# A two-layer mixer and mixture-of-experts trunk on one core: shorter reciprocal roots, the router's products ahead of the shared expert's, and narrow experts' rows gathered as half rows over 128 partitions

## The diff under test

1. `roots` works on one column, on two for attention's norms, on four for the key norm (`RH`), and on `nt * RH` for the call that took 16 (16 in layer 0, 8 in layer 1).
2. The shared expert's three matrices land on a semaphore of their own, `sh_in`, which PE waits for; DVE's `ffn_norm` no longer does.
3. PE's order in the router stage is changed, and ACT's with it: logits come before most of the shared expert's products, `shared_gate_up` alternates between banks 5 and 2, and half of the `shared_down` calls stand after the tables.
4. DVE sorts three rounds instead of eight before it announces the order (the 16 wide experts and the first three narrow ones); the other five rounds stand later. SP waits for the full order before it loads expert 2. `token_gates` stands after the index tables.
5. A narrow expert's rows are gathered as 128 half rows of 2 KB, by a new table `gi_half` (twice the row number, plus one on partitions 64 to 127), into 128 partitions; PE turns them in four blocks of 128 x 128 instead of eight, into one bank, and ACT's copy reads them from there.
6. The last semaphore `x_done` is replaced by `y_used`.

```diff
-                pe.wait_ge(ms["in"], seen(ms["in"], 16 * (5 + 2 * (len(tiles_of(l)) // 2))))
+                pe.wait_ge(ms["in"], seen(ms["in"], 16 * (2 + 2 * (len(tiles_of(l)) // 2))))
...
-                    if i >= 1:
-                        pe.wait_ge(ms["shg_ready"], shared + i)
+                    if i == 0:
+                        pe.wait_ge(ms["sh_in"], seen(ms["sh_in"], 48))
+                    elif i == 1:
+                        pe.wait_ge(y_used, y_before + nt - 1)
+                    else:
+                        pe.wait_ge(ms["shg_ready"], shared + i - 1)
...
                 h_turn(0)
+                h_turn(1)
                 logits(0)
-                h_turn(1)
                 logits(1)
-                shared_gate_up(0)
                 if nt > 2:
                     h_turn(2)
+                    shared_gate_up(0)
+                    h_turn(3)
                     logits(2)
+                    logits(3)
                     shared_gate_up(1)
-                    h_turn(3)
-                    logits(3)
+                    shared_gate_up(2)
                     shared_down(0)
-                    shared_gate_up(2)
                     positions()
+                    shared_gate_up(3)
                     shared_down(1)
-                    shared_gate_up(3)
-                    shared_down(2)
                 else:
+                    shared_gate_up(0)
+                    positions()
                     shared_gate_up(1)
-                    positions()
                     shared_down(0)
                 for i in range(nt):
                     table_step(i)
-                shared_down(nt - 1)
+                for i in range(nt // 2, nt):
+                    shared_down(i)
...
                         pe.wait_ge(S.g_in[j], m)
-                        turn_tile(gx[:, j, :], 0).then_inc(S.gT_sum, 1)
+                        if j == 0:
+                            turn_tile(gx[:, j, :], 0).then_inc(S.gT_sum, 1)
+                            return
+                        for k in range(KD // 2):
+                            last = tr(pb[:, 0, k * P:(k + 1) * P], gx[:, j, k * P:(k + 1) * P], ident)
+                        last.then_inc(S.gT_sum, 1)
...
-                        dve.wait_ge(ms["in"], seen(ms["in"], 16 * (5 + 2 * (nt // 2))))
+                        dve.wait_ge(ms["in"], seen(ms["in"], 16 * (2 + 2 * (nt // 2))))
...
-                for n in range(MANY // 8):
+                for n in range(MANY // 8 + 1):
                     eight(n, key_left if n else key)
...
                 for i in range(nt):
+                    if i == 2:
+                        sort_rest(range(MANY // 8 + 1, 6))
                     if i >= 2:
                         dve.wait_ge(ms["tab_sum"], seen(ms["tab_sum"]))
                     slots_of(i).then_inc(ms["onehot_ready"], 1)
                 dve.wait_ge(ms["onehot_ready"], sent(ms["onehot_ready"], nt))
-                token_gates()
+                sort_rest(range(6 if nt > 2 else MANY // 8 + 1, E // 8))
                 dve.wait_ge(ms["tab_sum"], seen(ms["tab_sum"], 2))
                 index_tables(step).then_inc(ms["index_ready"], 1)
+                token_gates()
                 end_phase(dve, "dve")
...
-            def roots(n, cols=8):
+            def roots(n, cols=1):
...
-                        rows = CAP if j == 0 else FEW
-                        nc.gpsimd.tensor_copy(idx_now[:, j:j + 1], gi[:, bass.ds(expert(e), 1)]).then_inc(S.gather_idx, 1)
+                        nc.gpsimd.tensor_copy(idx_now[:, j:j + 1], (gi if j == 0 else gi_half)[:, bass.ds(expert(e), 1)]).then_inc(S.gather_idx, 1)
...
-                        nc.gpsimd.indirect_dma_start(gx[0:rows, j, :], None, h_dram, bass.IndirectOffsetOnAxis(ap=idx_now[0:rows, j:j + 1], axis=0),
-                                                     bounds_check=NT * P - 1, oob_is_err=False).then_inc(S.g_in[j], 16)
+                        if j == 0:
+                            nc.gpsimd.indirect_dma_start(gx[:, j, :], None, h_dram, bass.IndirectOffsetOnAxis(ap=idx_now[:, j:j + 1], axis=0),
+                                                         bounds_check=NT * P - 1, oob_is_err=False).then_inc(S.g_in[j], 16)
+                        else:
+                            nc.gpsimd.indirect_dma_start(gx[:, j, 0:512], None, h_dram.rearrange("n (a d) -> (n a) d", a=2),
+                                                         bass.IndirectOffsetOnAxis(ap=idx_now[:, j:j + 1], axis=0),
+                                                         bounds_check=2 * NT * P - 1, oob_is_err=False).then_inc(S.g_in[j], 16)
```

More of the change, by code:

```diff
@@ L409, in trunk_kernel @@
         si_half = r.take(E, U32)
+        gi_half = r.take(E, U32)
         order = r.take(E, I32)
@@ L798, in _ @@
                     for i in range(NL):
-                        sp.wait_ge(x_done, i + 1)
+                        sp.wait_ge(y_used, sum(len(tiles_of(a)) for a in range(DEPTH)) + i + 1)
                         sp.dma_start(out[0, i * P:(i + 1) * P, :], x[:, i, :]).then_inc(ms["out_done"], 16)
@@ L1687, in turned @@
                         else:
[L1688 removed]
+                            last = ac(gT_few[:, j % 2].rearrange("p (f k) t -> p f k t", f=2), pb[:, 0, :].rearrange("p (k f t) -> p f k t", f=2, t=FEW), ACT.Copy)
                         last.then_inc(S.gT_ready, 1)
@@ L2331, in _ @@
                     if i == 0:
-                        roots(1)
+                        roots(1, RH)
                     for lv in range(2, 6):
```

79 lines of the change are left out of this document (39 added, 40 removed).

## The computation

```
def moe_ffn(h, p):
    T, D = h.shape
    scores = jax.nn.sigmoid((h @ p['router_w']).astype(jnp.float32))
    ...
    _, expert_idx = lax.top_k(jnp.where(expert_mask, sel, -jnp.inf), TOP_K)
    gate = jnp.take_along_axis(scores, expert_idx, axis=1)
    gate = gate / jnp.sum(gate, -1, keepdims=True) * ROUTED_SCALE
    ...
    def expert_block(acc, blk):
        tok, g, e = blk
        yb = swiglu(h_pad[tok], p['exp_w_gate'][e], p['exp_w_up'][e], p['exp_w_down'][e])
        return acc.at[tok].add(yb.astype(jnp.float32) * g[:, None]), None
    ...
    shared = swiglu(h, p['sh_w_gate'], p['sh_w_up'], p['sh_w_down'])
    return (acc[:T] + shared.astype(jnp.float32)).astype(h.dtype)
```

## Baseline

| what | value |
|---|---|
| median of 3 runs | 2409.51 us (2408.89 to 2410.64) |
| the profiled execution, its own time | 2411.02 us |
| its span in the trace | 2409.2 us, mean granted PE clock 0.921 |
| busy | PE 2023.9 us (84%), DVE 777.3 us, ACT 370.6 us, POOL 431.8 us |
| chain that ended last | PE 51%, DMA 30% (of it the experts' weights 26%), DVE 9%, ACT 4%, issue 3%, POOL 1% |
| moved by DMA | 569.64 MB, of them 37.82 MB by POOL's indirect transfers |

### Profiler output for the unedited kernel

One profiled execution on the slowest core, in us unless ns is written; L12 is line 12 of the kernel. 1 busy time (PEld: TensorE's weight loads), 2 busy tenths in 40 slices (PEclk: granted clock), 3 DMA queues, 4 the chain that ended last, 5 costly groups with the idle time before them and its releaser, 6 DMA issues.

```text
span 2409.2 us, 41595 instructions
## 1 busy us (share of the span) xinstructions
PE 2023.9 (84%) x16203; PEld 1170.3 (49%) x16203; DVE 777.3 (32%) x1639; ACT 370.6 (15%) x798; POOL 431.8 (18%) x601
## 2 busy tenths in 40 slices
PE   5997987888899888989884989788669998999992
PEld 3444666654464444444442456566435444444540
DVE  4102556654631111111113824565451111111114
ACT  0102322311101101111010123222101111111110
POOL 0001001112112222222221110111112222222221
PEclk8999989998979999999997999899779999999996
DMA  9882010012169999999995620000349999999983
GB/s 379 326 321 89 1 45 3 12 37 118 67 244 374 388 386 389 370 366 366 366 394 226 226 89 17 30 3 15 125 184 349 401 389 378 375 372 396 367 336 139
DMA packets 138174, 569.64 MB, mean 236 GB/s; under 512 B 26784, under 2 KB 37136, under 8 KB 104129
## 3 DMA queue, kind: packets, MB, share of 16 engines
q1 hardware_dynamic: 113472, 530.03, 57.2%
q0 software_dynamic: 24576, 37.82, 4.6%
HBM read 567.66 MB, written 46.22 MB: 255 GB/s over the span
## 4 chain that ended last, share of the span: by engine, by line
PE 51%; DMA 30%; DVE 9%; ACT 4%; issue 3%; SPq 2%; POOL 1%; POOLq 0%; DVEq 0%; ACTq 0%; PEldq 0%
DMA arena<-in_exp_w_up_dram 26%; PE pb L1351 11%; PE pb L871 7%; PE pb L1370 3%; PE pb L848 2%; PE pb L1354 2%; PE pb L1051 2%; PE pb L813 2%; PE pb L1271 2%; PE pb L936 1%; PE pb L902 1%; DMA arena<-in_ada_w_dram 1%; PE pb L1126 1%; PE pb L947 1%; PE pb L1004 1%
## 5 line engine op out<-in xcount | busy, mean ns | idle before, releaser
L1354 PE MATMUL pb<-arena 128*64 128x256 f32 x3072 | 353.8, 381 | 16.7 <-DMA arena<-in_exp_w_up_dram 16.1
L1351 PE MATMUL pb<-arena 128*128 128x512 f32 x512 | 261.9, 669 | 83.1 <-DMA arena<-in_exp_w_up_dram 80.6
L1354 PEld LDWEIGHTS pb<-arena 128*64 128x64 f32 x3072 | 215.5, 134 | 137.2 <-issue 39.9
L2275 DVE TENSOR_TENSOR arena<-arena,pb 128x128 f32<-128x128 f32 (+1 forms) x128 | 41.4, 323 | 674.2 <-ACT arena L1700 674.2
L1351 PEld LDWEIGHTS pb<-arena 128*128 128x128 f32 x512 | 106.4, 213 | 218.5 <-issue 213.7
L848 PE MATMUL pb<-arena 128*128 128x128 f32 x1136 | 158.2, 284 | 63.4 <-DVE arena L1741 54.1
L871 PE MATMUL pb<-arena 128*128 128x464 f32 (+3 forms) x480 | 187.2, 548 | 3.4 <-ACT arena L1437 3.4
L848 PEld LDWEIGHTS pb<-arena 128*128 128x128 f32 x1136 | 129.1, 144 | 124.8 <-issue 70.3
L1370 PE MATMUL pb<-arena 128*64 128x512 f32 x768 | 186.0, 604 | 1.6 <-DVE arena L2281 1.6
L1700 ACT ACTIVATE arena<-pb 128x128 f32<-128x128 f32 (+1 forms) x128 | 39.4, 308 | 936.6 <-PE pb L1354 559.0
L2320 POOL TENSOR_TENSOR arena<-arena 128x8 f32<-128x8 f32 (+1 forms) x42 | 71.4, 1701 | 566.5 <-DVE arena L1732 302.2
(11 more groups left out here) (299 smaller groups left out, 2626.5 us busy)
## 6 DMA issues: line engine op xcount, KB each, us to landing
arena<-in_exp_w_gate_dram SPq DMA_DIRECT2D x128, 1024.0 KB, 11.4
arena<-in_exp_w_up_dram SPq DMA_DIRECT2D x128, 1024.0 KB, 24.7
arena<-in_exp_w_down_dram SPq DMA_DIRECT2D x128, 1024.0 KB, 20.6
arena<-in_ada_w_dram SPq DMA_DIRECT2D x40, 1024.0 KB, 8.0
arena<-y_rows SPq DMA_DIRECT2D x36, 512.0 KB, 6.9
arena<-mod_rows SPq DMA_DIRECT2D x17, 512.0 KB, 6.7
arena<-in_ada_w_dram SPq DMA_DIRECT2D x4, 2048.0 KB, 15.6
arena<-in_w_in_dram SPq DMA_DIRECT2D x4, 1920.0 KB, 16.1
```

Source lines behind the costliest of these rows:

```text
L1351: last = mm(pb[:, 2 + j % 2, :], gT[:, j % 2, k, :], ring_gu[:, j, :, k, :], start=(k == 0), stop=(k == KD - 1))
L1354: last = mm(pb[f * FEW:(f + 1) * FEW, 2 + j % 2, 0:FF], gT_few[:, j % 2, k, :], ring_gu[:, j, :, k, f * P:(f + 1) * P], start=(k == 0), st ...
```

## Timing with the edit

New time over old: 0.9596, so faster.

The changed kernel is faster: the ratio of its time to the time before is 0.9596, 95% interval 0.956 to 0.9632, in the first runs (2304.8 to 2318.76 us beside 2408.31 to 2410.64), and 0.9598 (0.9572 to 0.9625) and 0.961 (0.9592 to 0.9627) when it was run again (e1 and e10 below). That is 97 us, where I had predicted 75 (2335 us, range 2305 to 2374). The direction and the range held; the size is 22 us too small, and comes out where the second rival ("more of the loss goes", 2312) stood.

What follows compares the result with a forecast made beforehand. The stream of weights was taken to set the walk; 7.4 + 9.5 + 20.0 + 4 + 34 = 75 us would take the median from 2409.5 to 2335 us. Range 2305 to 2374, the forecast's own 2320 to 2352.

Steps and rivals of the forecast that it cites:

- more of the loss goes: Second rival, 12%: half rows also even out the sixteen engines, halving the loss per group in the walks; 97 us, 2312.
- the walk's rate: Both layers' walks over the experts: half rows on 128 partitions end the weight stream's dips behind narrow gathers; 34 us.
- three shorter turns: Walks' start and end: shorter turns of narrow experts save 0.5 us at the start, 1.5 at the end; 4 us in all.
- Roots: Outside the two router stages: roots on fewer columns shorten the chain in attention, output projection, combine and end; 7.4 us.
- Router stage of layer 0: Logits and index tables come earlier, PE's two down products then hold the first turn: 693.15 to 683.7, 9.5 us.
- Router stage of layer 1: Earlier logits, positions and tables; the gather lands at 1782 and the first turn moves from 1801.95 to 1782, 20.0 us.
- The gathers stay as slow: Rival, 25%: the walk's dips come from reading scattered DRAM rows, not from the partitions; only 41 us come, 2369.
- Half rows cost more: Rival, 5%: narrow gathers have twice the descriptors; at 0.6 us more per gather the kernel is slower, 2426.
- lost to everything: Walks: upper bound from bytes at 415 GB/s, 4.0 and 3.5 us a group lost, 112 us over 15 groups each.

Runs made afterwards that it cites:

- e1: The changed kernel itself, run again for an undisturbed profile, against the kernel before: 2310.9 us, ratio 0.9598.
- e10: The changed kernel once more, on another chip, against the kernel before: 2318.82 us, ratio 0.961.
- e6: e2 with the narrow gather's 64 whole rows landing on partitions 32 to 95 instead of 0 to 63: 2336.38 us, 0.97 to the kernel before.
- e7: e2 with each narrow gather as two transfers of 64 half rows, both onto partitions 0 to 63: 2359.38 us, 0.9796 to the kernel before.
- e5: e2 with narrow gathers of 128 whole rows, partitions 64 to 127 receiving the same rows again: 2349.31 us, 0.9755 to the kernel before.
- e2: The changed kernel with the narrow gather of before (64 whole rows, 64 partitions, eight blocks to turn): 2368.95 us, 0.9854 to the kernel before.
- e3: The kernel before with only the narrow gather as 128 half rows and its four-block turn: 2354.49 us, ratio 0.9792.
- e4: The changed kernel, but PE turns each narrow expert's four blocks twice: 2314.78 us, 0.9626 to the kernel before.
- e8: The kernel before with only the shorter roots: 2391.65 us, ratio 0.9931.
- e11: e2 once more, on another chip, as base for the cut rows: 2364.05 us, 0.9818 to the kernel before.
- e12: e7 once more, beside its own base e11: 2358.35 us, 0.978 to the kernel before.
- e9: The changed kernel with each expert's slots dealt out over the partitions: 2348.54 us, 0.9742 to the kernel before; the changed kernel took 2318.82 on that chip.

## Looking back

### Why the prediction was right, and where it was short

The span by stretches, both profiles at clock 0.921; the starts are those of the wide experts' products:

| stretch | before | after | gain | predicted |
|---|---|---|---|---|
| start to the first wide expert, layer 0 | 696.32 | 682.74 | 13.6 | 2.05 + 9.5 + 0.5 |
| its 15 groups | 561.52 | 525.72 | 35.8 | 25 |
| end of that walk and combine | 126.56 | 120.61 | 6.0 | 2.2 + 1.5 |
| layer 1's attention and mixer | 313.76 | 319.17 | -5.4 | 0.95 |
| its router stage | 106.97 | 87.07 | 19.9 | 20.0 + 0.5 |
| its 15 groups | 523.87 | 510.19 | 13.7 | 9 |
| last wide expert to the end | 80.2 | 73.4 | 6.8 | 2.2 + 1.5 |
| sum | | | 90.3 | 75 |

**The step that failed** is the sizing of the walk's rate: "I take 0.55 and, since other stretches of layer 1 dip less, 0.2, for the 45 gathers", 34 us; the groups gained 49.5. The mechanism was the named one as far as it went: where the rows land sets the rate (e6), not their size (e7) or number (e5), and no other part of the change touches it (e2, e3). Why the place does so is open beyond what e6 says. The size came from one dip of three windows, less what a wide gather loses. Over all 38 narrow gathers the dip is wider: the ten rates above, before and after, differ by 315 GB/s x us in all, 0.77 us of stream at 410 GB/s per gather, times 45 = 35 us. The loss lay also in the two us at the issue itself, outside the three that I read; these are among the ten windows above (373 and 379 GB/s before, 419 and 406 now). In layer 1 the same sum gives 0.26 us, 12 us in all. A smaller part is PE's: three shorter turns a group save 3.3 us in the first groups of layer 0 and 2.8 in layer 1 (e4), where I had 0.5 each.

**Roots.** Right per piece. Outside the router stages I counted 7.4 us. The combine of layer 0 gained 6.0 where I had two roots and the shorter turns: all four tiles' roots lie on its path. e8, with the roots alone, shows it: from the last wide expert to the combine's last root it takes 122.1 us (1252.67 to 1374.77) instead of 126.6.

**Router stage of layer 0.** 13.5 us, where I had 9.5. The 2.05 us of the roots ahead of it are not to be seen (its first turn is at 585.96, not 583.1), but up to there the profiles of the same code differ by more: the root just ahead of that turn starts at 583.4 before, at 584.2 in e1, at 577.4 in e11 and at 585.3 in e12. And yet the positions are at 629.67, 2.4 earlier than 634.1 less 2.05: PE was through with its two shared products and the down product sooner than I had it, and DVE's wait is 1.7 instead of 3.3 us; the two down products behind the tables took 13.0 us and not 14 to 16, at a clock of 0.80 for the stage instead of 0.77. What I named as the bound, PE and the stage's end, not the gather, is so.

**Router stage of layer 1.** 19.9 against 20.0, and the distance 84.75 against 84. Here the gather does set the first turn (4.19 us of waiting), as predicted.

**What was given back.** Attention and mixer of layer 1 are 5.4 us longer, though PE's work there is unchanged and POOL's roots are shorter. Windows from the walk's last wide expert, from the combine's last root, and from the mixer's first key norm root, before and after:
```profile
1257.84:1384.40 126.56, 89.79 (x328) 44.69 (x329) 67.86 (x75) 10.08 (x17) 18.41 (x19) 0.82 0.63 237
1384.40:1509.23 124.83, 107.02 (x476) 70.47 (x475) 44.50 (x113) 35.56 (x89) 9.13 (x6) 0.93 0.19 63
1509.23:1698.16 188.93, 151.81 (x3510) 117.89 (x3508) 109.71 (x233) 48.27 (x110) 26.59 (x20) 0.93 0.05 18
```
```profile
1208.46:1329.07 120.61, 86.30 (x312) 42.40 (x313) 67.90 (x75) 10.07 (x17) 11.88 (x21) 0.83 0.67 253
1329.07:1456.98 127.91, 111.05 (x481) 72.86 (x480) 44.55 (x113) 35.52 (x89) 4.29 (x6) 0.92 0.20 61
1456.98:1648.24 191.26, 155.46 (x3508) 121.54 (x3507) 109.44 (x233) 47.62 (x110) 24.09 (x20) 0.89 0.05 17
```
PE does the same in the second and the third window and is busy 4.0 and 3.7 us longer, at a granted clock of 0.92 and 0.89 instead of 0.93 and 0.93. In e4, at 0.93 in the third window, it takes 188.8 us again. The whole stretch from layer 0's last wide expert to layer 1's first is 526.8 us at a mean clock of 0.866 in e1, 524.0 at 0.878 in e4 and 523.1 at 0.885 in e2. The clock differs from execution to execution, and it is the likely home, not a shown one, of the 7 us between these 90 and the 97 of the medians: the executions of e1 at 0.927 to 0.932 are 9 to 18 us shorter than the profiled one at 0.921.

**The last wait.** 5.1 of the 6.8 us at the end are SP's wait for PE's queue. It is 5.3 us in before, e2, e6, e8 and e11, and 0.2 in e1, e3, e4, e5, e7, e9, e10 and e12, the same in both runs of a kernel (read from this wait or from the length between the last output transfers and the end). It follows neither the gather's form nor PE's code (e2 and e5 differ in one size on POOL). No term of mine had it, and its cause stays open; it is a piece of luck of the changed kernel.

**Rivals.** "The gathers stay as slow" is out by e2 and e3. "Half rows cost more" is out by e7 and by the windows. "More of the loss goes" had the right time, with its reason half right: of the 4.0 us a group that I gave as lost to everything in layer 0, 2.3 went, more than half; in layer 1 0.95 of 3.5. That evening out the engines had a part in it is neither shown nor ruled out: no run separates it from the place of the rows, and e9, which by the estimate made the load worse, paid for it.

### What to carry to other kernels

Where a stream of large transfers is the bound, look at what small transfers beside it do to its rate, and average over all of them before pricing: one dip read closely gave two thirds of the loss. Try where the filled rows of such a transfer land before anything else: here the same rows cost the stream 20 GB/s on partitions 0 to 63 and next to nothing on 32 to 95, as long as more than 32 were filled. Where a row can be cut in two, partition p and p + 64 is a good place for the halves; in this walk the cutting itself cost nothing (e7). Before dealing rows out over more partitions, ask which engine carries each, and read the DMA share with the rate: 378 GB/s at a share of 1.00 were slower packets, 365 at 0.94 were for the most part engines without work.

### What the runs showed of the hardware

- Up to 64 rows of 4 KB (38 on average) beside a saturated stream slow it to 298 GB/s in the sixth us behind their issue (mean of 38) when they land on partitions 0 to 63; the same rows on partitions 32 to 95 leave the walk at 398 GB/s instead of 378, although 32 of those 38 still land below partition 64. That twice the rows and bytes over 128 partitions could be faster (e5) I had not expected.
- The same rows dealt out more widely (e9) cost 30 us, with the DMA share down to 0.94 in layer 1; the rate while the engines are busy falls far less.
- The end of the program holds 5.3 us or 0.2 us, the same each time for one kernel, with no cause that the traces show.
- The walk's groups repeat within 0.1 us from chip to chip (37.97 and 37.98, 35.60 and 35.69; 35.73 and 35.69, 34.72 and 34.78), while the whole time moves by 0.5% with a granted clock between 0.921 and 0.932: for a question on one stage its own window tells more than the median.
